# Layer 1's attention: the first two pairs' scores move among the context values, three weight units are rounded one by one, and two other units are split earlier

## The chip, the cores and the metric

One core of a Trainium2 chip runs the whole program. The metric is device time in microseconds of one execution. Engines: PE (matmuls), DVE, ACT and POOL (element work), SP (issues the weight loads). Each engine works through its own program in the order written and waits there at semaphores, so what is written behind a waiting instruction on the same engine waits with it.

## The reference, cut to what matters

Two transformer layers over 512 latent and 256 context tokens, width 1024, in fp32. Layer 1's mixer is a neighbourhood attention with 16 heads: each query sees a window of the latent grid with a relative position bias, and all context tokens.

```python
q, k, v = [to_heads(t, C_HEADS) for t in jnp.split(hl @ w_in, 3, axis=-1)]
qc, kc, vc = [to_heads(t, C_HEADS) for t in jnp.split(hc @ w_in, 3, axis=-1)]
s = jnp.where(col_ok, q_seg @ k_seg * scale + bias, NEG)
p = softmax(concat([s, q_seg @ kc * scale]))
o = p_loc @ v_seg + p_ctx @ vc
yl = from_heads(o) @ w_out
```

## The kernel before, in words

**Weights.** All weight matrices come in units of 128 x 1024 numbers, in one fixed order, through rings of three. For each unit SP loads `w_raw`, ACT rounds it to `w_hi` (`feed`, L855), and POOL or DVE takes the rest, `w_lo = w_raw - w_hi` (`low_part`, L537); a table `by_dve` says which. PE then makes three products (hi·hi, hi·lo, lo·hi) for each unit, in `fm_unit` (L1746) or `tm_product` (L1773). The rounding and the split are here called hi and lo of a unit. Where an engine does its hi or lo stands in its own program, at a call of `feed(unit)`, which does all units up to that one. In layer 1 the units are, in order: `qk1` (16, projections of queries and keys), `v1L` (8, values of the latent tokens), `v1C` (8, the same weights for the context values, with lo by DVE), `out1L` (8, output projection, lo by POOL).

**Attention of layer 1.** It goes over 32 pairs, each two heads at one tile of 128 queries; pairs 0 to 3 belong to query tile 0, pairs 4 to 7 to tile 1, and so on, and from pair 16 on the tiles come again for the other heads. For pair p: PE computes scores(p) (L1929) into PSUM banks of parity p; POOL has written bias(p), two halves (L806), into the one buffer `bias_m`; DVE adds scores and bias and takes the row maximum, max(p), two halves (L1359), and negates it, negm(p) (L1367); ACT takes exp(p), two halves (L957); PE transposes the probabilities, turns(p) (L1950), in two halves; ACT and DVE copy one half each out of PSUM, evac(p) (L946, L1377); PE makes values(p) (L1985). After each odd pair PE makes norms (L1997), ACT copies them (inverse, L965), DVE multiplies, and ACT and DVE round the result into `h_hi` and `h_lo` (L976, L1418).

PE's order is scores(p), turns(p-1), values(p-2), and norms when p is odd. DVE's order is max(p), negm(p), evac(p-1), so an evac is queued behind the next pair's maximum. ACT's order is evac(p-1), then for even p the inverse of an earlier pair, then exp(p), then for even p the rounding of an earlier pair. POOL's order is bias(p), each half only after the same half of max(p-1) has read the buffer, and for p below 4 a copy of value rows (L817).

**What lies around it.** PE puts scores(0) after the sixth of the eight `v1C` units, and scores(1) after all of them. ACT takes exp(0), copies both context value tiles out of PSUM (L1174), and then rounds `out1L` units 0, 1 and 2 in one go, before evac(0) and exp(1). POOL splits these units before bias(2), bias(4) and bias(6). ACT rounds the third `qk1` unit after squaring two context tiles (L844), POOL splits it after two row roots (L735, L737). The last `out1L` unit is split by POOL.

Of the kernel before, what the change touches and what calls it, by code (L numbers as in the profile page):

```python
# [238 lines left out]
def build(nc, a, out):  # L239
# [14 lines left out]
    def sp(name):  # L254
        return start[name]

    by_dve = [False] * n_units
    for name, n, step in (("fi0C", 2 * FT, 2), ("fo0C", FT, 1), ("v1C", KT, 1)):
        for u in range(sp(name) + step - 1, sp(name) + n, step):
            by_dve[u] = True  # L260
    by_dve[sp("v0")] = True
    low_no = [sum(x == by_dve[u] for x in by_dve[:u]) for u in range(n_units)]

    with ExitStack() as ctx:
# [452 lines left out]
        def _(pool):  # L717
# [7 lines left out]
            def feed(s):  # L725

                while fed[0] <= s:
                    if not by_dve[fed[0]]:
                        low_part(pool, fed[0])
                    fed[0] += 1  # L730
# [52 lines left out]
            feed(sp("qk1") + 1)  # L783
            for i in range(CT):
                post("fo0C", i)
            for i in range(CT):
                pre("mix1", LT + i)
            feed(sp("v1C") + KT - 1)
# [1 line left out]
            pool.memset(bias_m[:, 2 * P:4 * P], 0.0)  # L790
            split = lambda x: x.rearrange("p (b r c) -> p b r c", r=8, c=8)
            for p, (t, g, f) in enumerate(PAIRS[1]):
                if p % 2 == 0 and 0 < p <= 2 * RING:
                    feed(sp("out1L") + p // 2 - 1)

                if p == 0:
                    pool.wait_ge(rel_in, 16 * 32)
                for x in range(2):
                    if p:
                        pool.wait_ge(at_r, 2 * (PAIR0[1] + p - 1) + x + 1)  # L800
                    at = 0
                    for first, n in near_runs(t):
                        top = BIAS_RUN - 1 - 8 * (first - 2 * t + 2)
                        run = rel[:, g, 7 - (2 * f + x), top:top + 1]
                        run = bass.AP(run.tensor, run.offset, [list(run.ap[0]), [-8, n], [-BIAS_ROW, 8], [-1, 8]])
                        last = pool.tensor_tensor(split(bias_m[:, 4 * P * x + at:4 * P * x + at + CH * n]), run,  # L806
                                                  split(near_b[:, t, at:at + CH * n]), ALU.add)
                        at += CH * n
                    last.then_inc(at_b, 1)
                if p < 4:  # L810

                    if p == 0:
                        pool.wait_ge(pre_xs, PRE["mix1"] + NT)
                    pool.wait_ge(v_act, NT + LT)
                    u, rows = (2, 0, 3, 1)[p], slice(0, 64) if p % 2 == 0 else slice(64, P)
                    pool.wait_ge(at_b, 2 * (p + 1))
                    pool.tensor_copy(v_mix[rows, p // 2, :], c_v[rows, u, :]).then_inc(v_mixed, 1)  # L817
                    pool.wait_ge(v_mixed, p + 1)
            feed(sp("out1L") + 7)
            for i in range(3):  # L820
                post("out1L", i)
# [14 lines left out]
        def _(act):  # L836
# [96 lines left out]
                    for m in late_loads.get((name, j), ()):  # L933
                        mod_load(act, m)

            def attention(layer, meanwhile):

                pairs, q0, c0 = PAIRS[layer], PAIR0[layer], CHUNK0[layer]
                prob = (prob0, prob1)[layer]

                def evacuate(p):
                    m = min(s_cols(layer, p), 4 * P)
                    act.wait_ge(at_ta, q0 + p + 1)
                    if p >= 2:
                        act.wait_ge(at_o, 2 * (q0 + p - 1))
                    act.activation(turned_probs(layer, p)[:, 0, 0:m], ps(4, 0, m), ACT.Copy).then_inc(at_ea, 1)  # L946
                    if s_cols(layer, p) > m:
                        act.wait_ge(at_t5, fifths(layer, p))
                        act.activation(turned_probs(layer, p)[:, :, m:m + P],
                                       ps(4, 0, 2 * P).rearrange("p (x n) -> p x n", x=2), ACT.Copy).then_inc(at_e5, 1)  # L950

                def softmax(p):
                    n, c = s_cols(layer, p), c0 + p // 2
                    act.wait_ge(at_m, q0 + p + 1)
                    for x in range(2):
                        head = 2 * (p % 2) + x
                        act.activation(prob[:, p % 2, x, 0:n], prob[:, p % 2, x, 0:n], ACT.Exp,  # L957
                                       bias=negm[:, c % 2, head:head + 1], scale=SCALE if layer == 0 else 1.0,
                                       accum_out=rowsum[:, c % 2, head:head + 1]).then_inc(at_p, 1)

                def inverse_rows(c):
                    act.wait_ge(at_rr, 4 * (c0 + c + 1))
                    if c0 + c:
                        act.wait_ge(at_lo, c0 + c)
                    act.activation(mixed_out(layer), ps(6 + (c0 + c) % 2, 2 * P, 4 * P), ACT.Copy).then_inc(at_rc, 1)  # L965

                def high(c):
                    t, g, f = pairs[2 * c]
                    src = mixed_out(layer).rearrange("p (f n) -> p f n", f=2)
                    act.wait_ge(at_on, c0 + c + 1)  # L970
                    if layer == 0:
                        act.activation(h_hi[:, f:f + 2, t * P:(t + 1) * P], src, ACT.Copy).then_inc(at_hi, 1)
                        return
                    for i in range(2):
                        dst, order = group_out(layer, t, g, f + i)
                        last = act.activation(dst(h_hi), order(src[:, i]), ACT.Copy)  # L976
                    last.then_inc(at_hi, 1)

                n_pairs = len(pairs)
                for p in range(n_pairs + 3):  # L980
                    if 1 <= p <= n_pairs:
                        evacuate(p - 1)
                    if p % 2 == 0 and p >= 4:
                        inverse_rows(p // 2 - 2)
                    if p < n_pairs:
                        softmax(p)
                    if p == 0:
                        meanwhile()
                    if p % 2 == 1 and p < n_pairs and layer == 0:
                        c = c0 + p // 2  # L990
                        act.wait_ge(at_shift, c + 1)
                        act.activation(sm[:, c % 2, 1, :], sm[:, c % 2, 0, :], ACT.Exp).then_inc(at_sink, 1)
                    if p % 2 == 0 and p >= 4:
                        high(p // 2 - 2)
# [107 lines left out]
                for m in in0_later.get((i, 1), ()):  # L1102
                    mod_load(act, m)
            gate_store(0)
            attention(0, lambda: None)


            feed(sp("out0C"))
# [34 lines left out]
            feed(sp("qk1") + 1)  # L1143
            for i in range(CT):
                post_square("fo0C", i, FT)
            for i in range(CT):
                pre_square("mix1", LT + i, range(NT), (post_x, POST["fo0C"] + i + 1))


            feed(sp("qk1") + RING - 1)  # L1150
            for i in range(16):
                s = sp("qk1") + i
                feed(s + RING - 1)
# [17 lines left out]
            def layer1_values(name, tiles):  # L1171
                for i, t in enumerate(tiles):
                    wait_tm(act, name, i, KT)
                    act.activation(c_v[:, t, :], ps(tm_bank(name, i), 0, D), ACT.Copy).then_inc(v_act, 1)  # L1174
                feed(sp(name) + KT + RING - 1)

            feed(sp("v1C") + 1)
            layer1_values("v1L", L_TILES)
            feed(sp("v1C") + 7)
            attention(1, lambda: layer1_values("v1C", C_TILES))  # L1180
            feed(sp("out1L") + 7)
            for i in range(3):
                post_square("out1L", i, KT)
# [25 lines left out]
        def _(dve):  # L1209
# [486 lines left out]
                pre_low("mix1", i, mix1)  # L1696
            feed(sp("v1C") + KT - 1)
            attention(1)
            for i in range(3):
                post_norm("out1L", i, i, KT)  # L1700
                if i:
                    pre_scale("ffn1L", i - 1, L_TILES)
# [22 lines left out]
        def _(pe):  # L1725
# [179 lines left out]
                           tiles, two_halves(name), ready=lambda k: pe.wait_ge(ff_lo, f0 + k + 1), before=claim_tile(name),  # L1905
                           tail=tail)

            def attention(layer, start):

                pairs, q0, c0 = PAIRS[layer], PAIR0[layer], CHUNK0[layer]  # L1910
                prob = (prob0, prob1)[layer]
# [89 lines left out]
                    read_by((bank,), (at_on, c0 + c + 1))  # L2001

                n_pairs = len(pairs)
                for p in range(n_pairs + 2):
                    if p == 0:
                        start(lambda: scores(0))
                    elif p < n_pairs:
                        scores(p)
                    if 1 <= p <= n_pairs:
                        turns(p - 1)  # L2010
                    if p >= 2:
                        values(p - 2)
                        if p % 2 == 1:
                            norms(p // 2 - 1)
# [163 lines left out]
            gate_turn(0)  # L2178
            claim(7)
            keep_busy(7, 6)  # L2180
            attention(0, lambda first: first())


            pe.wait_ge(gl_lo, NT)
# [53 lines left out]
                read_by((b, b + 1), (v_act, NT + i + 1))  # L2238
            pe.wait_ge(fe1_act, 16)

            def context_values(first_scores):
                tm_product("v1C", KT, h_act, C_TILES, two_halves("v1C"), before=claim_tile("v1C"),
                           after=lambda k: first_scores() if k == 5 else None)
                for i in range(CT):
                    read_by((4 + 2 * i, 5 + 2 * i), (v_act, NT + LT + i + 1))

            attention(1, context_values)
            def out1_between(i, k):
                if (i, k) == (LT - 1, KT - RING):
                    read_by((0, 1), (post_n, POST["out1L"] + 1))  # L2250
# [41 lines left out]
```

## Time and profile before

| what | value |
|---|---|
| runs shown | 1710.32 us median of 3 (1709.58 to 1711.84) |
| the profiled execution's own time | 1710.0 us |
| its span, first to last instruction | 1708.2 us |
| PE busy | 1659.3 us, 97% of the span |
| VectorE (DVE), ACT, POOL busy | 744.8, 643.2, 684.6 us |
| mean granted TensorE clock | 0.996 of full |

The chain of work that ended last is PE for 89% of the span. So the place to look is where PE is idle, and what ended each idle stretch. In the rows below a timeline row is: start, length, engine, line, operation, tiles, shape, count of merged instructions, and in square brackets the idle time before it with what ended it.

### The profile page before, as it was taken

The page shows a single profiled execution, that of the slowest core. Times are in us where ns is not written, and L with a number is a line of the kernel's source. Part 1 is how long each engine was busy: PE and PEld are TensorE (multiplying, and loading weights), DVE is VectorE, ACT ScalarE, POOL GpSimd, SP SyncE. Part 2 cuts the span into 40 slices and gives each one's busy share as a digit, 9 for nine tenths or more (in the row PEclk, how much of TensorE's full clock was granted, in tenths as well). Part 3 has the DMA queues.
Part 4 walks back from the last instruction along what each step waited for, and adds up shares of the span by engine and source line. Part 5 has one row for each costly group of instructions (what it writes and reads, how often), then busy time and mean ns, then how long its engine had stood idle before and what let it go on. Part 6 is the DMA issues. An engine that isn't in the chain of part 4 may idle for free.

```text
span 1708.2 us, 25721 instructions
## 1 busy us (share of the span) xinstructions
PE 1659.3 (97%) x10146; PEld 1383.5 (81%) x10146; DVE 744.8 (44%) x1147; ACT 643.2 (38%) x1118; POOL 684.6 (40%) x453
## 2 busy tenths in 40 slices
PE   6999999998999999999999999999999999999997
PEld 4868886787887887879999878887888888888885
DVE  4836557717598644404655320016762441011103
ACT  4242126726422122223555442236763422222221
POOL 2311232048554545545641142325433544444443
PEclk9999999999999999999999999999999999999999
DMA  9742201034565655534666627342002442333331
GB/s 357 255 121 79 49 15 50 2 86 124 160 198 190 220 151 183 169 99 123 174 173 189 189 84 130 90 117 69 2 2 62 136 146 89 111 99 99 96 102 62
DMA packets 211987, 207.17 MB, mean 121 GB/s; under 512 B 16262, under 2 KB 180636, under 8 KB 211612
## 3 DMA queue, kind: packets, MB, share of 16 engines
q1 hardware_dynamic: 199208, 165.53, 32.3%
q10 hardware_dynamic: 12660, 39.99, 7.6%
q8 instruction: 82, 1.34, 0.3%
q14 instruction: 37, 0.30, 0.1%
HBM read 203.37 MB, written 2.13 MB: 120 GB/s over the span
## 4 chain that ended last, share of the span: by engine, by line
PE 89%; DVE 3%; issue 2%; POOL 2%; ACT 2%; DMA 1%; SPq 0%; DVEq 0%; POOLq 0%; ACTq 0%
PE ps L1746 45%; PE ps L1773 26%; PE ps L1929 3%; PE ps L1985 3%; PE ps L2044 3%; PE ps L1950 3%; POOL w_lo L537 2%; PE ps L1863 1%; PE ps L1824 1%; PE ps L1997 1%; ACT w_hi L855 1%; PE ps L2025 1%; DVE full L1257 1%; DMA mod_early<-in_w_mod 1%; ACT prob L957 1%
## 5 line engine op out<-in xcount | busy, mean ns | idle before, releaser
L537 POOL TENSOR_TENSOR w_lo<-w_raw,w_hi 128x1024 fp32r<-128x1024 f32 (+1 forms) x220 | 561.1, 2553 | 850.3 <-ACT w_hi L855 850.1
L1746 PE MATMUL ps<-h_hi,w_hi 128*128 128x512 f32 (+1 forms) x1488 | 496.0, 352 | 5.2 <-POOL w_lo L537 5.1
L1746 PE MATMUL ps<-h_hi,w_lo 128*128 128x512 f32 (+1 forms) x1488 | 491.6, 349 | 0.0
L1746 PE MATMUL ps<-h_lo,w_hi 128*128 128x512 f32 (+1 forms) x1488 | 490.6, 348 | 0.0
L855 ACT ACTIVATE w_hi<-w_raw 128x1024 fp32r<-128x1024 f32 (+1 forms) x273 | 286.6, 1051 | 329.4 <-PE ps L1773 282.4
L1746 PEld LDWEIGHTS ps<-h_hi,w_hi 128*128 128x128 f32 x1488 | 269.6, 189 | 49.0 <-issue 12.8
L1746 PEld LDWEIGHTS ps<-h_hi,w_lo 128*128 128x128 f32 x1488 | 269.3, 189 | 36.4
L1746 PEld LDWEIGHTS ps<-h_lo,w_hi 128*128 128x128 f32 x1488 | 269.3, 189 | 35.9
L537 DVE TENSOR_TENSOR w_lo<-w_raw,w_hi 128x1024 fp32r<-128x1024 f32 x53 | 69.7, 1316 | 195.4 <-ACT w_hi L855 195.4
L1327 DVE TENSOR_TENSOR hid_f<-silu_g,ps 128x512 f32<-128x512 f32 (+1 forms) x66 | 39.3, 595 | 253.4 <-PE ps L1746 252.9
L1773 PE MATMUL ps<-w_hi,hid_hi 128*128 128x512 f32 x440 | 136.1, 390 | 1.5 <-POOL w_lo L537 1.0
L1773 PE MATMUL ps<-w_hi,hid_lo 128*128 128x512 f32 x440 | 135.5, 389 | 0.0
L1773 PE MATMUL ps<-w_lo,hid_hi 128*128 128x512 f32 x440 | 135.5, 389 | 0.0
L928 ACT ACTIVATE hid_hi<-hid_f 128x512 fp32r<-128x512 f32 (+1 forms) x66 | 37.0, 560 | 240.9 <-DVE hid_f L1327 240.9
L1773 PEld LDWEIGHTS ps<-w_hi,hid_hi 128*128 128x128 f32 x440 | 82.2, 188 | 20.3 <-issue 2.2
L1773 PEld LDWEIGHTS ps<-w_lo,hid_hi 128*128 128x128 f32 x440 | 82.6, 188 | 17.2
L1773 PEld LDWEIGHTS ps<-w_hi,hid_lo 128*128 128x128 f32 x440 | 82.6, 188 | 17.1
L922 ACT ACTIVATE silu_g<-ps 128x512 f32<-128x512 f32 (+1 forms) x66 | 34.6, 524 | 145.0 <-PE ps L1746 144.7
L957 ACT ACTIVATE prob<-prob,negm 128x512 f32<-128x512 f32 (+2 forms) x112 | 78.2, 699 | 28.0 <-DVE negm L1367 19.1
L1773 PE MATMUL ps<-w_hi,h_hi 128*128 128x512 f32 x256 | 80.0, 394 | 3.3 <-POOL w_lo L537 3.3
L1773 PE MATMUL ps<-w_lo,h_hi 128*128 128x512 f32 x256 | 78.9, 390 | 0.0
L1773 PE MATMUL ps<-w_hi,h_lo 128*128 128x512 f32 x256 | 78.9, 389 | 0.0
(228 smaller groups left out, 1916.4 us busy)
## 6 DMA issues: line engine op xcount, KB each, us to landing
w_raw<-in_w_ffn_in SPq DMA_DIRECT2D x132, 512.0 KB, 3.9
w_raw<-in_w_ffn_out SPq DMA_DIRECT2D x66, 512.0 KB, 3.6
mod_raw<-in_w_mod ACTq DMA_DIRECT2D x42, 512.0 KB, 4.6
w_raw<-in_na_w_in SPq DMA_DIRECT2D x32, 512.0 KB, 3.8
mod_early<-in_w_mod SPq DMA_DIRECT2D x30, 512.0 KB, 10.5
full<-in_w_mod ACTq DMA_DIRECT2D x15, 512.0 KB, 5.3
w_raw<-in_ab_w_in SPq DMA_DIRECT2D x18, 256.0 KB, 7.5
w_raw<-in_ab_w_in SPq DMA_DIRECT2D x9, 512.0 KB, 4.3
```

Of the source, the lines that this page charges most:

```text
L537: eng.tensor_tensor(w_lo[:, u % RING, 0:width], w_raw[:, u % RAW, 0:width], w_hi[:, u % RING, 0:width].bitcast(F32), ALU.subtract).then_in ...
L855: act.activation(w_hi[:, u % RING, 0:width], w_raw[:, u % RAW, 0:width], ACT.Copy).then_inc(w_hi_done, 1)
L922: act.activation(silu_g[:, f % 2, 0:width], ps(2 * (f % 2), 0, width), ACT.Silu)\
L928: act.activation(hid_hi[:, j * width:(j + 1) * width], hid_f[:, f % 2, 0:width], ACT.Copy)\
L957: act.activation(prob[:, p % 2, x, 0:n], prob[:, p % 2, x, 0:n], ACT.Exp, bias=negm[:, c % 2, head:head + 1], scale=SCALE if layer == 0 el ...
L1327: dve.tensor_tensor(hid_f[:, f % 2, 0:width], silu_g[:, f % 2, 0:width], ps(2 * (f % 2) + 1, 0, width), ALU.mult).then_inc(ff_full, 1)
L1746: mm = pe.matmul(o[0], sta(x, o), mov(y, o), start=first and n == 0, stop=last and n == 2)
L1773: mm = pe.matmul(o, act(x, k, t), w[y][:, c:c + n], start=k == 0 and (x, y) == ("hi", "hi") and first_in_bank(name, i, c), stop=k == n_uni ...
L1929: mm = pe.matmul(ps(scores_bank(layer, p, x), at, at + width), q, kk[:, col:col + width], start=at % 512 == 0, stop=i == len(runs[x]) - 1, ...
L1950: mm = pe.transpose(ps(4 + x, j * P, (j + 1) * P), probs(p, x, j), ident[:])
L1985: mm = pe.matmul(ps(bank, at, at + P, 64 * x, 64 * x + 64), value_tile(p, x, j), turned_probs(layer, p)[:, x, j * P:(j + 1) * P], start=j ...
L2044: mm = pe.matmul(place(t), h_act(x, k, t), w[y][:, at:at + width], start=k == 0 and (x, y) == ("hi", "hi") and (first or t in (0, 3)), sto ...
```

## The change

Four edits in the program. PE: scores(0) now follows the fifth `v1C` unit and scores(1) the sixth; the last two units are then done tile by tile (`tail=2`), and the loop's own scores start with pair 2. ACT: exp(0) and exp(1) come first, then the two copies of context values, then the loop; `out1L` units 0, 1, 2 are rounded one by one after exp(2), exp(4), exp(6). POOL: the splits of these units move from before bias(2), bias(4), bias(6) to behind them. ACT and POOL take the third `qk1` unit before the squares and roots of the context tiles' next norm, and DVE splits the last `out1L` unit, after the attention. Layer 0's calls only get new arguments, with the same order of work.

```diff
+    by_dve[sp("out1L") + KT - 1] = True
...
@@ gpsimd
             for i in range(CT):
                 post("fo0C", i)
+            feed(sp("qk1") + RING - 1)
             for i in range(CT):
                 pre("mix1", LT + i)
...
             for p, (t, g, f) in enumerate(PAIRS[1]):
-                if p % 2 == 0 and 0 < p <= 2 * RING:
-                    feed(sp("out1L") + p // 2 - 1)
...
                     pool.wait_ge(v_mixed, p + 1)
+                if p % 2 == 0 and 0 < p <= 2 * RING:
+                    feed(sp("out1L") + p // 2 - 1)
@@ scalar
+                for p in range(early):
+                    softmax(p)
+                meanwhile()
                 for p in range(n_pairs + 3):
...
-                    if p < n_pairs:
+                    if early <= p < n_pairs:
                         softmax(p)
-                    if p == 0:
-                        meanwhile()
+                    if layer == 1 and p % 2 == 0 and 0 < p <= 2 * RING:
+                        feed(sp("out1L") + p // 2 - 1)
...
+            feed(sp("qk1") + RING - 1)
             for i in range(CT):
                 pre_square("mix1", LT + i, range(NT), (post_x, POST["fo0C"] + i + 1))
-            feed(sp("qk1") + RING - 1)
...
-                feed(sp(name) + KT + RING - 1)
...
-            attention(1, lambda: layer1_values("v1C", C_TILES))
+            attention(1, 2, lambda: layer1_values("v1C", C_TILES))
@@ vector
             attention(1)
+            feed(sp("out1L") + KT - 1)
@@ tensor
+                start(scores)
                 for p in range(n_pairs + 2):
-                    if p == 0:
-                        start(lambda: scores(0))
-                    elif p < n_pairs:
+                    if early <= p < n_pairs:
                         scores(p)
...
-                           after=lambda k: first_scores() if k == 5 else None)
+                           after=lambda k: scores(k - 4) if 4 <= k < 6 else None, tail=2)
```

## Rows read from the trace of the kernel before

**Rows 1.** The page's first line.

```profile
span 1708.2 us, 25721 instructions
```

**Rows 2.** Timeline of PE at the attention's start: the stall, then the settled pace.

```profile
1162.95 1.13 PE L1929 MATMUL ps<-c_k,c_q 64*128 64x256 f32 x8
1164.01 1.09 PE L1950 MATMUL ps<-ident,prob 128*128 128x128 f32 x8
1165.04 1.13 PE L1929 MATMUL ps<-c_k,c_q 64*128 64x256 f32 x8
1168.44 1.57 PE L1950 MATMUL ps<-ident,prob 128*128 128x128 f32 x8 [2.27 <-ACT prob L957]
...
1175.34 0.61 PE L1997 MATMUL ps<-ident,sm 128*64 128x128 f32 x8
1175.88 1.25 PE L1929 MATMUL ps<-c_k,c_q 64*128 64x192 f32 x12
1177.05 1.09 PE L1950 MATMUL ps<-ident,prob 128*128 128x128 f32 x8
1178.08 1.09 PE L1985 MATMUL ps<-prob_t,c_v 128*64 128x128 f32 x16
1179.10 1.24 PE L1929 MATMUL ps<-c_k,c_q 64*128 64x192 f32 x12
```

**Rows 3.** Timeline of DVE there: a maximum, and negm twice.

```profile
1158.73 0.21 DVE L1367 TENSOR_SCALAR negm<-raw_max 128x2 f32<-128x2 f32 x1
...
1164.11 0.69 DVE L1359 CUSTOM_DVE_ANT_0 prob<-ps,bias_m 128x512 f32<-128x512 f32 x1 [5.17 <-PE ps L1929]
...
1165.46 2.08 DVE L1367 TENSOR_SCALAR negm<-raw_max 128x2 f32<-128x2 f32 x1
```

**Rows 4.** Timeline of POOL there: a split, and biases of tiles 0 and 1.

```profile
1165.16 2.35 POOL L537 TENSOR_TENSOR w_lo<-w_raw,w_hi 128x1024 fp32r<-128x1024 f32 x1 [4.43 <-ACT w_hi L855]
1167.48 1.30 POOL L806 TENSOR_TENSOR bias_m<-rel,near_b 128x256 f32<-128x256 f32 x2
...
1174.92 1.59 POOL L806 TENSOR_TENSOR bias_m<-rel,near_b 128x192 f32<-128x192 f32 x4
```

**Rows 5.** Timeline of ACT there: three roundings, an exp, an evac, an inverse.

```profile
1163.98 2.94 ACT L855 ACTIVATE w_hi<-w_raw 128x1024 fp32r<-128x1024 f32 x3
...
1167.57 0.72 ACT L957 ACTIVATE prob<-prob,negm 128x512 f32<-128x512 f32 x1 [0.17 <-DVE negm L1367]
...
1177.75 0.60 ACT L946 ACTIVATE prob_t<-ps 128x512 f32<-128x512 f32 x1 [0.70 <-PE ps L1950]
1178.24 0.38 ACT L965 ACTIVATE on<-ps 128x256 f32<-128x256 f32 x1
```

**Rows 6.** Windows: length, busy (instructions) of PE, PEld, DVE, ACT, POOL; PEclk, DMA, GB/s.

```profile
386.00:392.00 6.00, 3.69 (x17) 2.73 (x16) 5.24 (x4) 4.26 (x8) 5.83 (x5) 1.00 0.27 77
...
1169.46:1172.86 3.40, 3.40 (x24) 2.57 (x23) 1.25 (x5) 1.79 (x5) 3.11 (x5) 0.50 0.28 112
...
1329.89:1333.28 3.39, 3.39 (x13) 3.03 (x14) 2.99 (x6) 2.77 (x6) 2.05 (x1) 0.50 0.03 5
```

**Rows 7.** Timelines around the third projection unit: ACT, then POOL, then PE.

```profile
982.36 0.19 ACT L844 ACTIVATION_READ_ACCUMULATOR junk<-ps 128x1 f32 x1
...
989.64 1.04 ACT L855 ACTIVATE w_hi<-w_raw 128x1024 fp32r<-128x1024 f32 x1
...
983.58 0.55 POOL L737 TENSOR_TENSOR rs_post<-ms_post,half_neg 128x1 f32<-128x1 f32 x1
...
993.81 0.47 PE L1746 MATMUL ps<-h_hi,w_hi 128*128 128x512 f32 x1 [1.53 <-POOL w_lo L537]
```

**Rows 8.** Timelines around the last output unit (POOL, PE), and a split by DVE.

```profile
1303.66 2.37 POOL L537 TENSOR_TENSOR w_lo<-w_raw,w_hi 128x1024 fp32r<-128x1024 f32 x1 [3.04 <-ACT w_hi L855]
...
1306.18 0.70 PE L1773 MATMUL ps<-w_hi,h_hi 128*128 128x512 f32 x2 [1.03 <-POOL w_lo L537]
...
1154.76 1.23 DVE L537 TENSOR_TENSOR w_lo<-w_raw,w_hi 128x1024 fp32r<-128x1024 f32 x1 [1.49 <-ACT w_hi L855]
```

More of the change, by code:

```diff
@@ L934, in ffn_in, with attention @@
                         mod_load(act, m)
-            def attention(layer, meanwhile):
+            def attention(layer, early, meanwhile):
                 pairs, q0, c0 = PAIRS[layer], PAIR0[layer], CHUNK0[layer]
@@ L1104, in _ @@
             gate_store(0)
-            attention(0, lambda: None)
+            attention(0, 1, lambda: None)
             feed(sp("out0C"))
@@ L1906, in ffn_out, with attention @@
                            tail=tail)
-            def attention(layer, start):
+            def attention(layer, early, start):
                 pairs, q0, c0 = PAIRS[layer], PAIR0[layer], CHUNK0[layer]
@@ L2180, in _ @@
             keep_busy(7, 6)
-            attention(0, lambda first: first())
+            attention(0, 1, lambda scores: scores(0))
             pe.wait_ge(gl_lo, NT)
@@ L2239, in _, with context_values @@
             pe.wait_ge(fe1_act, 16)
-            def context_values(first_scores):
+            def context_values(scores):
                 tm_product("v1C", KT, h_act, C_TILES, two_halves("v1C"), before=claim_tile("v1C"),
-                           after=lambda k: first_scores() if k == 5 else None)
+                           after=lambda k: scores(k - 4) if 4 <= k < 6 else None, tail=2)
                 for i in range(CT):
                     read_by((4 + 2 * i, 5 + 2 * i), (v_act, NT + LT + i + 1))
-            attention(1, context_values)
+            attention(1, 2, context_values)
             def out1_between(i, k):
```

## The prediction

> **What bounds the kernel now.** The page comes first: PE is busy nearly all of the 1708.2 us span [rows 1], so time can only be won or lost where PE idles or runs at a lower clock. The view of PE's waits names those places, and the timelines show what each engine did there. Three matter here.
>
> At the attention's start PE finishes scores(2) and then idles 2.27 us ahead of turns(1), waiting for ACT's exp(1) [rows 2]. DVE shows why exp(1) is late: negm(1) takes 2.08 us where negm(0) takes 0.21 [rows 3], and it ends just as POOL's 2.35 us split of `out1L` unit 0 ends [rows 4]. That split sits there because ACT had just rounded three units in one go, 2.94 us, ahead of evac(0) and exp(1) [rows 5]. Behind the stall the granted clock is 0.50, the 1.2 GHz level, for 3.40 us, in which PE is busy throughout [rows 6]; at the full level this work is half as long, so it costs 1.70 us. From there on PE's groups follow each other without idle time [rows 2].
>
> The second place is the third `qk1` unit: PE idles 1.53 us for POOL's split, whose rounding came only at 989.64, behind the squarings [rows 7]. The third is the last `out1L` unit: PE idles 1.03 us for a split that takes POOL 2.37 us [rows 8].
>
> **The change part by part.**
>
> *First pairs' scores.* scores(0) moves one unit ahead and scores(1) two, and nothing is added on PE. exp(0) and exp(1) are then done before the last context values are, so turns(0), scores(2), turns(1), values(0) can run back to back: evac(0) no longer waits behind three roundings. The 2.27 us and the 1.70 us of low clock go. One more change between kinds of matmul costs some tenth of a microsecond, which I leave out. The tile order of the last two units holds their ring slots one tile longer; no unit waits for these slots before pair 2.
>
> *Third projection unit.* The ACT squares of `fo0C` end at 982.55 and POOL's roots at 984.13 [rows 7], so the rounding can end near 983.6 and the split, 2.37 us [rows 8], near 986.5, well before PE wants it at 992.28 (993.81 less 1.53). The 1.53 us go. The roots that are now behind this split serve context tiles that PE turns only after the fourth unit, so that cover is several units deep. Were it gone, they could be late by at most one split, 2.4 us.
>
> *Last output unit.* DVE's split takes 1.23 us against POOL's 2.37 [rows 8], from 1303.66 to 1304.89, before the 1305.15 at which PE stopped. DVE has only finished the attention, so it stands idle there, and the 1.03 us go.
>
> *Roundings one by one, splits behind the bias.* This is the part that costs. Before, POOL's splits of units 1 and 2 had their roundings ready. Now ACT rounds unit 0 only after exp(2), and POOL, after bias(2), waits for it. **bias(3) is queued behind that wait and that split**, max(3) needs bias(3), and exp(3) and turns(3) need max(3). I work this out from the start of scores(2), called 0:
>
> - max(2) starts at 1.16 (1162.95 to 1164.11), negm(2) 1.35 later (1164.11 to 1165.46) and takes 0.21 [rows 2, 3]; POOL runs nothing beside it. With 0.03 to hand over, exp(2) starts at 2.75.
> - Two halves of 0.72 end at 4.19 [rows 5]. The rounding alone takes 1.04 [rows 7]: 5.23. For ACT's handover to POOL I take 0.15; the rounding before ended near 1164.96, a third of 2.94 after 1163.98, and POOL began at 1165.16, so it lies between 0 and 0.2 [rows 4, 5].
> - The split takes 2.35: 7.73. The first half of bias(3), half of 1.30, ends at 8.38 [rows 4]; handed over in 0.15, max(3) starts at 8.53.
> - 1.35 + 0.21 + 0.03 later, at 10.12, exp(3) starts, and turns(3) can start 0.87 after that (1167.57 to 1168.44 [rows 2, 5]): **10.99**.
>
> PE's own work from 0 to turns(3), by start-to-start times [rows 2]: scores(2), scores(3) 1.06 each, turns(1), turns(2) 1.03 each, values(0), values(1) 1.02 each, norms 0.54, scores(4) 1.17: 7.93. So PE idles 3.1 us, and 0.2 more between the halves, since exp's second half comes 0.72 after the first and four transposes take 0.52: **3.3 us**.
>
> The same follows at pairs 4 to 5. From the start of turns(3): evac(3) can start after 0.70, the inverse 0.49 later takes 0.38 [rows 5], and exp(4) starts at about 1.6; DVE, which has max(4) behind max(3) and evac(2), gets there at nearly the same time. Then 1.44 + 1.04 + 0.15 + 2.35 end the split at 6.58. Bias(5) takes 0.80 a half [rows 4]; its second half, handed over, starts its maximum at 8.32, and from there it is 0.73 + 0.21 + 0.03 to exp(5), 9.29, and 0.87 to turns(5): 10.16. PE's work to there is 0.2 + 1.03 + 1.02 + 1.17 + 1.03 + 1.02 + 0.54 + 1.17 = 7.18. PE idles 3.0 + 0.2 = **3.2 us**, and again **3.2 us** from turns(5) to turns(7) with unit 2. After that POOL has no split left. SP's loads of units 3 to 5 now wait for the later splits, but PE takes the first of these units only after all 32 pairs. Together 9.7 us. The bounds: if ACT's rounding or POOL's handover were hidden in part, each stall could lose about 0.4; if the maxima, evacs and inverses queue more tightly than I set them, it could gain as much: 8.5 to 11.
>
> *The clock after these stalls.* The trace has no such stall, so I bound it. A PE stall of 2.31 us (386 to 392) left the clock at 1.00, while the one of 2.27 us at this place and a 3.41 us idle stretch before 1329.89 were each followed by 0.50 for about 3.4 us [rows 6]. My stalls of 3.2 lie nearest the last one, so I take it that the clock falls. After turns(3) and turns(5) most of that is absorbed, since PE has 3 us to spare before the next stall; only the transposes ahead of the next evac count, 0.4 us each at most. After turns(7) it counts in full: 1.7. Sum 2.5, bounds 0 and 3 x 1.7 = 5.1.
>
> By the Trainium skill, page "TensorE: Matmul & The Clock Gate", Part 1, the low clock is the default and sustained activity releases it, so idle time takes it back. By that rule alone every one of the three stalls would be followed by the 1.2 GHz level, as in the sum; the 386 to 392 window does not agree, so the trace leaves room for fewer.
>
> **Sum**, against the profiled execution's 1710.0 us (1.8 around its span): 1710.0 - 2.27 - 1.70 - 1.53 - 1.03 = 1703.5; + 9.7 + 2.5 = 1715.7. The profiled execution stands 0.3 below the median of the runs shown, so I predict **1716.0**.
>
> **The rivals.**
>
> *Stalls, but no low clock after them.* For it: the 2.31 us stall without one. Then 1703.5 + 9.7 + 0.3 = 1713.5.
>
> *Faster: the splits are covered.* One mechanism: bias(3), bias(5) and bias(7) reach `bias_m` before DVE wants them, so none of the three stalls forms and only the gains stay: 1703.5 + 0.3 = 1703.8. It decides at one point: POOL must begin the split so early that it and half a bias are done 1.16 us after scores(3) starts, at 3.11 + 1.16 = 4.3 after scores(2); that is a start at 1.2. Against it: exp(2), ahead of the rounding on ACT, only starts at 2.75. It would need ACT to round elsewhere than the diff says.
>
> *Worse.* DVE's evac(2) and evac(4) are queued behind the late maxima, and if they too run into PE's next groups, each stall grows by up to 1.3, the length of a maximum: 1716 + 4 = 1720.
>
> *It does not do what it says:* only the first stall forms, because the lateness it leaves lets POOL catch up: 1703.8 + 3.3 + 1.7 = 1708.8. Against it: the chain from turns(3) to turns(5) is by itself 3 us longer than PE's work.
>
> **How the numbers follow.** Chances: forecast 0.52, no low clock 0.23, worse 0.08, faster 0.11, first stall only 0.06. 0.2%, 3.4 us, is about what a measurement of this kernel can tell from no change; the median of before is 1710.3, so slower begins at 1713.7 and faster at 1706.9. Slower: 0.52 + 0.08 and 0.10 of the no-clock case, which lies on the border: 0.70. Same: the other 0.13 and the 0.06: 0.19. Faster: 0.11. The range reaches from 1711.7, the no-clock case with the low clock of 1329.89, 1.7 us, gone too, to 1720; outside lie the faster case, the first-stall case and a little above. The forecast's own range is 1713.5 to 1719.
>
> **What would show it.** Right: PE's waits list three stalls of some 3 us at turns (L1950) for exp (L957), pairs 3, 5, 7, some 10 us apart, with DVE's maximum (L1359) waiting for POOL's `bias_m` ahead of them and POOL's split for ACT's `w_hi`; no stall at turns(1), and none at the two units. Wrong: a bias written in time, splits (L537) before exp(2), or PE busy all through 1165 to 1205.

## The result, and the profile after

| | before | after |
|---|---|---|
| median of 20 runs each | 1710.61 us (1708.92 to 1714.19) | 1715.57 us (1712.57 to 1718.32) |
| the profiled execution's own time | 1710.0 us | 1716.9 us |
| its span | 1708.2 us | 1715.1 us |
| PE busy | 1659.3 us | 1664.9 us |

The ratio of the times is 1.0026, with an interval of 1.0019 to 1.0033: the changed kernel is slower by 5.0 us. The three stalls that the prediction set up are there. In the changed file the line numbers differ by one to three: turns is L1953, exp L958, the maximum L1361, bias L805, ACT's rounding L856, the split L538.

The page's first line, and the row of PE's waits (total us, times, longest) for the attention:

```profile
span 1715.1 us, 25722 instructions
```

```profile
PE ps L1953 <- ACT prob L958: 8.4, 5, 3.3
```

The timeline of PE at the attention's start, against [rows 2]: the stall at turns(1) is gone, and PE now idles ahead of turns(3), turns(5) and turns(7).

```profile
1165.27 1.14 PE L1932 MATMUL ps<-c_k,c_q 64*128 64x256 f32 x8
...
1171.39 0.61 PE L2000 MATMUL ps<-ident,sm 128*64 128x128 f32 x8
1171.93 1.24 PE L1932 MATMUL ps<-c_k,c_q 64*128 64x192 f32 x12
1176.51 1.63 PE L1953 MATMUL ps<-ident,prob 128*128 128x128 f32 x8 [3.33 <-ACT prob L958]
...
1186.73 1.36 PE L1953 MATMUL ps<-ident,prob 128*128 128x128 f32 x8 [1.43 <-ACT prob L958]
...
1197.07 1.71 PE L1953 MATMUL ps<-ident,prob 128*128 128x128 f32 x8 [3.12 <-ACT prob L958]
```

Why turns(3) is late is read backwards over three engines. ACT's timeline: exp(2), the rounding of `out1L` unit 0 right behind its second half, and exp(3), which waits for DVE's negm.

```profile
1168.19 0.72 ACT L958 ACTIVATE prob<-prob,negm 128x512 f32<-128x512 f32 x1 [0.57 <-DVE negm L1369]
...
1169.62 1.04 ACT L856 ACTIVATE w_hi<-w_raw 128x1024 fp32r<-128x1024 f32 x1
...
1175.64 0.72 ACT L958 ACTIVATE prob<-prob,negm 128x512 f32<-128x512 f32 x1 [4.50 <-DVE negm L1369]
```

POOL's timeline: three splits, each after idling for `w_hi`, and bias(3) behind the first.

```profile
1170.79 2.35 POOL L538 TENSOR_TENSOR w_lo<-w_raw,w_hi 128x1024 fp32r<-128x1024 f32 x1 [8.63 <-ACT w_hi L856]
1173.10 1.31 POOL L805 TENSOR_TENSOR bias_m<-rel,near_b 128x256 f32<-128x256 f32 x2
...
1180.87 2.35 POOL L538 TENSOR_TENSOR w_lo<-w_raw,w_hi 128x1024 fp32r<-128x1024 f32 x1 [3.62 <-ACT w_hi L856]
...
1190.89 2.36 POOL L538 TENSOR_TENSOR w_lo<-w_raw,w_hi 128x1024 fp32r<-128x1024 f32 x1 [4.35 <-ACT w_hi L856]
```

DVE's timeline: max(2), then max(3), max(5) and max(7), each after some 5 us of waiting for POOL's `bias_m`.

```profile
1166.64 0.69 DVE L1361 CUSTOM_DVE_ANT_0 prob<-ps,bias_m 128x512 f32<-128x512 f32 x1 [0.57 <-PE ps L1932]
...
1173.95 0.69 DVE L1361 CUSTOM_DVE_ANT_0 prob<-ps,bias_m 128x512 f32<-128x512 f32 x1 [5.14 <-POOL bias_m L805]
...
1184.17 0.69 DVE L1361 CUSTOM_DVE_ANT_0 prob<-ps,bias_m 128x512 f32<-128x512 f32 x1 [4.89 <-POOL bias_m L805]
...
1194.55 0.69 DVE L1361 CUSTOM_DVE_ANT_0 prob<-ps,bias_m 128x512 f32<-128x512 f32 x1 [5.25 <-POOL bias_m L805]
```

So the chain is: ACT's rounding, POOL's wait, POOL's split, bias, maximum, exp, turns. POOL's 8.63 us of idling cost nothing by themselves; what costs is the bias queued behind them.

The two units did what they should [rows 7, 8]. Timelines of POOL, DVE and PE: the third `qk1` unit's split, the last `out1L` unit's split by DVE, and PE entering that unit with no idle time in brackets. PE's list of waits has none at the third `qk1` unit either.

```profile
986.06 2.39 POOL L538 TENSOR_TENSOR w_lo<-w_raw,w_hi 128x1024 fp32r<-128x1024 f32 x1
```

```profile
1311.71 1.23 DVE L538 TENSOR_TENSOR w_lo<-w_raw,w_hi 128x1024 fp32r<-128x1024 f32 x1 [26.59 <-ACT w_hi L856]
```

```profile
1313.08 0.70 PE L1776 MATMUL ps<-w_hi,h_hi 128*128 128x512 f32 x2
```

Windows of the changed kernel (length, busy time and instructions of PE, PEld, DVE, ACT, POOL, then PEclk, DMA share, GB/s), against [rows 6]. Five stretches have 0.50, the 1.2 GHz level:

```profile
92.02:95.43 3.41, 3.41 (x11) 2.68 (x11) 2.08 (x4) 0.00 (x0) 0.00 (x0) 0.50 0.62 162
392.40:395.80 3.40, 3.40 (x12) 2.60 (x11) 3.17 (x2) 0.36 (x1) 3.23 (x3) 0.50 0.52 155
1177.46:1180.87 3.41, 3.41 (x25) 2.75 (x25) 1.79 (x6) 3.15 (x8) 0.00 (x1) 0.50 0.00 0
1197.94:1201.35 3.41, 3.41 (x24) 2.75 (x25) 1.85 (x6) 2.61 (x8) 1.60 (x4) 0.50 0.03 7
1337.89:1341.29 3.40, 3.40 (x10) 2.69 (x9) 1.77 (x5) 1.53 (x5) 2.49 (x1) 0.50 0.02 5
```

The 1.43 us stall, ahead of turns(5), is followed by the full clock:

```profile
1186.73:1190.13 3.40, 3.35 (x36) 2.75 (x36) 2.53 (x9) 3.31 (x9) 0.00 (x0) 1.00 0.00 0
```

And the kernel before, at the same places as the first two:

```profile
92.02:95.43 3.41, 3.41 (x20) 2.95 (x21) 1.82 (x3) 0.00 (x0) 0.00 (x0) 1.00 0.54 146
389.30:392.70 3.40, 3.40 (x18) 2.85 (x19) 2.64 (x3) 0.96 (x2) 3.30 (x3) 1.00 0.54 159
```

The first two lie long before anything that the change touches, so the profiled spans can't simply be subtracted: the first alone is 1.70 us of work that took 3.41. Landmarks on PE's timeline show how much of the 6.9 us belongs to the change; first three rows of after, then the same work in before.

```profile
887.84 0.36 PE L1749 MATMUL ps<-h_hi,w_hi 128*128 128x256 f32 x1 [0.17 <-POOL w_lo L538]
...
1210.96 0.61 PE L2000 MATMUL ps<-ident,sm 128*64 128x128 f32 x8
...
1336.64 1.09 PE L1866 MATMUL ps<-ident,xs 128*128 128x128 f32 x8 [3.42 <-DVE xs L1219]
```

```profile
885.88 0.36 PE L1746 MATMUL ps<-h_hi,w_hi 128*128 128x256 f32 x1
...
1202.87 0.60 PE L1997 MATMUL ps<-ident,sm 128*64 128x128 f32 x8
...
1329.77 1.91 PE L1863 MATMUL ps<-ident,xs 128*128 128x128 f32 x8 [3.41 <-DVE xs L1217]
```

With the first norms, 1175.34 before [rows 2] and 1171.39 after, as a fourth landmark, the later kernel stands at +1.96, -3.95, +8.09 and +6.87 us (in the order of time). The differences are a ledger:

| stretch | measured | predicted |
|---|---|---|
| up to 885.88, not touched by the change | +1.96 | 0 |
| to the first norms: third `qk1` unit, stall and low clock at turns(1) | -5.91 | -1.53 - 2.27 - 1.70 = -5.50 |
| to the norms at 1202.87: the new stalls and the clock after them | +12.04 | 9.7 + 2.5 = +12.2 |
| to 1329.77: last `out1L` unit | -1.22 | -1.03 |

The last three add up to +4.9 us, close to the 5.0 us between the medians. In these two profiles the change gains 7.1 us and gives back 12.0.

### The profile page after: what moved, and what is told of

The parts are those of the page before. It is cut to its first block, busy times and chain, and to the rows that moved or that the text cites. A ratio compares the mean times of both kernels' runs of the same rounds, so it can differ in the third digit from the quotient of the medians.

```text
span 1715.1 us, 25722 instructions
## 1 busy us (share of the span) xinstructions
PE 1664.9 (97%) x10146; PEld 1387.4 (81%) x10146; DVE 747.0 (44%) x1148; ACT 642.6 (37%) x1118; POOL 682.1 (40%) x452
## 4 chain that ended last, share of the span: by engine, by line
PE 87%; POOL 3%; issue 3%; DVE 3%; ACT 3%; DMA 1%; SPq 0%; DVEq 0%; POOLq 0%; ACTq 0%
PE ps L1749 43%; PE ps L1776 26%; PE ps L2046 3%; PE ps L1932 3%; PE ps L1988 3%; POOL w_lo L538 3%; PE ps L1953 2%; ACT w_hi L856 1%; PE ps L1827 1%; PE ps L1866 1%; DVE prob L1361 1%; PE ps L2027 1%; ACT prob L958 1%; PE ps L2000 1%; DMA mod_early<-in_w_mod 1%
## 5 line engine op out<-in xcount | busy, mean ns | idle before, releaser
L538 POOL TENSOR_TENSOR w_lo<-w_raw,w_hi 128x1024 fp32r<-128x1024 f32 (+1 forms) x219 | 559.1, 2555 | 859.0 <-ACT w_hi L856 859.0
L856 ACT ACTIVATE w_hi<-w_raw 128x1024 fp32r<-128x1024 f32 (+1 forms) x273 | 286.8, 1051 | 329.0 <-PE ps L1776 286.5
L538 DVE TENSOR_TENSOR w_lo<-w_raw,w_hi 128x1024 fp32r<-128x1024 f32 x54 | 72.1, 1336 | 220.9 <-ACT w_hi L856 220.9
L958 ACT ACTIVATE prob<-prob,negm 128x512 f32<-128x512 f32 (+2 forms) x112 | 78.2, 699 | 36.8 <-DVE negm L1369 27.8
```

What stands on the lines that cost most here:

```text
L538: eng.tensor_tensor(w_lo[:, u % RING, 0:width], w_raw[:, u % RAW, 0:width], w_hi[:, u % RING, 0:width].bitcast(F32), ALU.subtract).then_in ...
L856: act.activation(w_hi[:, u % RING, 0:width], w_raw[:, u % RAW, 0:width], ACT.Copy).then_inc(w_hi_done, 1)
```

## The experiments

The theory (A in the expectations) is the prediction's: the bias is late because it is queued on POOL behind the wait for the rounding and behind the split. Unless said otherwise an edit is made to the changed kernel; medians are set against runs of the kernel before on the same chip.

**later_splits**: the splits go to where their roundings have long been done.

```diff
-                if p % 2 == 0 and 0 < p <= 2 * RING:
-                    feed(sp("out1L") + p // 2 - 1)
+                if p % 2 == 0 and 4 <= p <= 2 * RING + 2:
+                    feed(sp("out1L") + p // 2 - 2)
```

> The changed kernel, but POOL splits the three output units behind the biases of pairs 4, 6 and 8 instead of 2, 4 and 6; ACT's order is untouched. Theory A (the biases of pairs 3, 5, 7 are queued on POOL behind the wait for ACT's rounding and behind the split): each rounding is two pairs old when POOL comes to it, POOL does not wait, and the three stalls at turns(3), turns(5), turns(7) go; with the 1.7 us of half clock behind the last one, that is 1703.8 us, ratio to before about 0.996. Theory B (the roundings themselves, which now stand on ACT between an exp and the next evac, hold the attention up): nothing changes, about 1715.6 us, and the stalls stay.

Measured: 1704.95 us, ratio 0.9953 (0.994 to 0.9967). The three stalls are gone with ACT's order untouched, so the theory holds and its rival falls. One stall of 0.69 us was not expected. Timelines of PE, POOL and DVE:

```profile
1181.54 1.36 PE L1953 MATMUL ps<-ident,prob 128*128 128x128 f32 x8 [0.69 <-ACT prob L958]
```

```profile
1176.55 2.40 POOL L538 TENSOR_TENSOR w_lo<-w_raw,w_hi 128x1024 fp32r<-128x1024 f32 x1
```

```profile
1176.35 2.75 DVE L1420 TENSOR_TENSOR h_lo<-on,h_hi 128x128 fp32r<-128x128 f32 x2
```

DVE's two remainders (the `h_lo` of the mixed rows) take 2.75 us where the same pair took 0.55 in the changed kernel (at 1186.34), and they end at 1179.10, just after the split (1176.55 + 2.40 = 1178.95). The next maximum is queued behind them.

**wait_only**: as later_splits, with the wait for the rounding put back where the change has it, and no split there.

```diff
+                if p % 2 == 0 and 0 < p <= 2 * RING:
+                    pool.wait_ge(w_hi_done, sp("out1L") + p // 2)
```

> As the kernel with the splits two pairs later, but POOL still waits behind the biases of pairs 2, 4 and 6 for the rounding, with nothing to split there. This parts the wait from the split's 2.35 us. Theory A: the bias of pair 3 starts 2.35 us sooner than in the changed kernel, so the first stall shrinks from 3.33 to about 1.0 and the others from 3.2 to about 0.8; in all 2.6 us of stalls and no half clock, 1706.4 us. Theory B: as the changed kernel, 1715.6 us. If the wait did all the harm and the split none, the stalls would stay at 3.2 each.

Measured: 1712.38 us, ratio 1.0002 (0.9991 to 1.0013): a miss, some 5 us more than expected (6.0 us by the times, of which 1.1 is the kernel before itself, 1711.75 in these runs for 1710.61). The first stall came out as worked out, but the others were longer, and even pairs stalled too. The profiled execution is the slowest of the eleven, 1716.63 us. Timelines of PE (the first three of six stalls), POOL and DVE:

```profile
1176.28 1.36 PE L1955 MATMUL ps<-ident,prob 128*128 128x128 f32 x8 [1.02 <-ACT prob L960]
1180.26 1.36 PE L1955 MATMUL ps<-ident,prob 128*128 128x128 f32 x8 [0.42 <-ACT prob L960]
1185.49 1.36 PE L1955 MATMUL ps<-ident,prob 128*128 128x128 f32 x8 [1.23 <-ACT prob L960]
```

```profile
1176.98 2.36 POOL L538 TENSOR_TENSOR w_lo<-w_raw,w_hi 128x1024 fp32r<-128x1024 f32 x1
```

```profile
1177.90 1.46 DVE L1371 TENSOR_SCALAR negm<-raw_max 128x2 f32<-128x2 f32 x1
```

The first moved split now lay beside negm(4), which took 1.46 us where 0.17 is usual and ended as the split did; the other two lay beside DVE's remainders, which took 2.71 and 2.75 us. So this run mixed the price of the wait with that of a split beside DVE; wait_clean, below, parts them.

**one_go**: the early scores stay, but the three roundings are again done in one go ahead of evac(0), and the splits stand ahead of the biases, as before.

```diff
@@ gpsimd
+                if p % 2 == 0 and 0 < p <= 2 * RING:
+                    feed(sp("out1L") + p // 2 - 1)
                 if p == 0:
...
-                if p % 2 == 0 and 0 < p <= 2 * RING:
-                    feed(sp("out1L") + p // 2 - 1)
@@ scalar
-                    if layer == 1 and p % 2 == 0 and 0 < p <= 2 * RING:
-                        feed(sp("out1L") + p // 2 - 1)
...
+                feed(sp(name) + KT + RING - 1)
```

> The changed kernel with the old roundings and splits: ACT rounds the three output units in one go behind the two copies of context values, POOL splits before the biases of pairs 2, 4 and 6. Only the early scores and the two sooner units are left of the change. Theory A: ACT's roundings, 2.94 us, stand ahead of evac(0), so turns(1) waits about 2.5 us for its PSUM bank, as long as the 2.27 us before, perhaps with half clock behind it; the early scores gain nothing by themselves, and the time is that of before less 2.6 us for the two units, 1707.5 to 1708. Rival: the early scores alone are worth the stall and the low clock, 4 us, and the time is about 1703.8.

Measured: 1708.96 us, ratio 0.9984 (0.9975 to 0.9993). The early scores gain nothing while the three roundings stand in ACT's queue: evac(0) is late instead of exp(1). Timelines of ACT and PE:

```profile
1164.33 2.94 ACT L856 ACTIVATE w_hi<-w_raw 128x1024 fp32r<-128x1024 f32 x3
```

```profile
1167.90 1.06 PE L1952 MATMUL ps<-ident,prob 128*128 128x128 f32 x8 [2.59 <-ACT prob_t L947]
```

**sooner_units**: the kernel before with the two earlier splits alone.

```diff
+    by_dve[sp("out1L") + KT - 1] = True
...
+            feed(sp("qk1") + RING - 1)
...
+            feed(sp("out1L") + KT - 1)
```

> The kernel before with two edits of the change alone: the third projection unit rounded and split ahead of the squares and roots, the last output unit split by DVE. Theory: the idle stretches of 1.53 and 1.03 us go and nothing comes in their place, 1707.8 us, ratio 0.9985. Rival: the row roots that now stand behind POOL's split, and DVE's additions that run beside it, make the context tiles late at their turning, and the 1.5 us come back there: 1709.3 us.

Measured: 1708.27 us, ratio 0.9976 (0.9964 to 0.9988). Both idle stretches are gone; their 1.53 + 1.03 us would be 0.9985, inside the interval. The stall at turns(1) has its old length, but what followed it differs from before. PE's timeline, then windows at the stall in layer 0 and at this one:

```profile
1166.18 1.36 PE L1954 MATMUL ps<-ident,prob 128*128 128x128 f32 x8 [2.27 <-ACT prob L959]
```

```profile
390.18:393.58 3.40, 3.40 (x12) 2.72 (x11) 3.01 (x2) 0.53 (x1) 3.23 (x3) 0.50 0.53 163
1166.20:1169.60 3.40, 3.35 (x33) 2.40 (x33) 2.14 (x7) 2.76 (x7) 3.06 (x5) 1.00 0.50 159
```

Here the clock stayed at 1.00 after the 2.27 us and fell after the other stall, the reverse of the profile of before [rows 6].

**odd_splits**: the splits follow bias(5), bias(7) and bias(9), so that DVE's next remainder comes after each split and not beside it.

```diff
-                if p % 2 == 0 and 0 < p <= 2 * RING:
-                    feed(sp("out1L") + p // 2 - 1)
+                if p % 2 == 1 and 5 <= p <= 2 * RING + 3:
+                    feed(sp("out1L") + (p - 5) // 2)
```

> The changed kernel with POOL's three splits behind the biases of pairs 5, 7 and 9. Theory A: POOL neither waits nor stands in the way of a bias, so there is no stall at turns(3), (5), (7). With the splits behind even pairs, DVE's 0.55 us remainder of the mixed rows (two groups, two inputs each) took 2.75 us beside a split and one stall of 0.69 us was left; behind odd pairs that remainder is done before the split begins, and no stall over 0.3 us should be left in the attention: 6.5 us less than before, ratio 0.996 or a little under. Rival: a split beside any pair's maximum costs some half a microsecond wherever it stands, so stalls of 0.5 to 0.7 us show up at other pairs.

Measured: 1705.95 us, ratio 0.9969 (0.9957 to 0.9981). The row of PE's waits for exp, which read 8.4 us in the changed kernel:

```profile
PE ps L1953 <- ACT prob L958: 0.5, 2, 0.3
```

So what the change lost came from where the splits and their wait stand. The 0.69 us stall of later_splits went too; the expected 0.996 lies inside the interval.

**wait_clean**: the wait as in wait_only, with the splits far away, after bias(13), bias(15) and bias(17).

```diff
+                if p % 2 == 1 and 13 <= p <= 2 * RING + 11:
+                    feed(sp("out1L") + (p - 13) // 2)
                 if p % 2 == 0 and 0 < p <= 2 * RING:
-                    feed(sp("out1L") + p // 2 - 1)
+                    pool.wait_ge(w_hi_done, sp("out1L") + p // 2)
```

> Again the wait without the split, behind the biases of pairs 2, 4 and 6, but with the splits themselves far away, behind the biases of pairs 13, 15 and 17. In the first try the moved splits held DVE's negm(4) for 1.46 us and its remainder for 2.71, and stalls at pairs 4, 6 and 8 came on top. Theory A: only the three stalls of the wait stay, 1.0 at turns(3) and about 0.8 at turns(5) and turns(7), with 0.3 between the halves each: 3.4 us, so 3.1 us less than before, ratio 0.998. Rival: if the stalls at the even pairs came from the wait itself, they stay, and the time is that of before.

Measured: 1709.83 us, ratio 0.9989 (0.998 to 0.9998). PE's timeline has just three stalls in the attention's start, none at an even pair:

```profile
1172.55 1.36 PE L1955 MATMUL ps<-ident,prob 128*128 128x128 f32 x8 [1.03 <-ACT prob L960]
...
1180.47 1.36 PE L1955 MATMUL ps<-ident,prob 128*128 128x128 f32 x8 [0.70 <-ACT prob L960]
...
1188.50 1.36 PE L1955 MATMUL ps<-ident,prob 128*128 128x128 f32 x8 [0.81 <-ACT prob L960]
```

The wait alone costs 1.03 of the first stall's 3.33 us; the other 2.30 is nearly the split's length, 2.35. The stalls at even pairs in wait_only thus came from where its splits lay. The three stalls with the gap of some 0.3 us between the halves of each make 3.4 us, and against odd_splits, which differs in the wait and in where the splits lie, the medians stand 3.9 us apart. Against the kernel before, the run gained 1.0 us by the medians where 3.1 was expected, and the expected 0.998 is the very end of the interval; this remainder was not traced.

**no_early**: odd_splits with PE's order of scores and ACT's order of exps as before.

```diff
-            attention(1, 2, lambda: layer1_values("v1C", C_TILES))
+            attention(1, 1, lambda: layer1_values("v1C", C_TILES))
...
-                            after=lambda k: scores(k - 4) if 4 <= k < 6 else None, tail=2)
+                            after=lambda k: scores(0) if k == 5 else None)
...
-            attention(1, 2, context_values)
+            attention(1, 1, context_values)
```

> The kernel with the splits behind pairs 5, 7 and 9, but PE's scores and ACT's exps in the order of before: scores(0) behind the sixth unit, scores(1) behind the last. It shows what the early scores are worth once the roundings stand one by one. Theory A: exp(1) now waits for nothing but its own scores, max(1) starts 1.16 us after scores(1), and turns(1) waits about 0.45 us, 0.2 more between its halves: 5.9 us less than before, ratio 0.9965. Rival: the early scores carry the gain; then turns(1) stalls about 2.3 us as before, with or without half clock, and the time is 2.6 to 4.3 us less than before.

Measured: 1703.27 us, ratio 0.9959 (0.9945 to 0.9973). PE's timeline shows what the early scores had covered:

```profile
1169.02 1.36 PE L1953 MATMUL ps<-ident,prob 128*128 128x128 f32 x8 [0.39 <-ACT prob L958]
```

That is 0.4 us, and the medians of odd_splits and no_early can't tell it from nothing, since their intervals overlap. The first pairs' scores, the edit that the change is named after, are worth little once the three roundings are parted and the splits stand later. Which of the two ended the stall at turns(1) no run parts: before, the roundings stood ahead of exp(1) on ACT [rows 5], and the first split lay beside negm(1) [rows 3, 4]. later_splits, odd_splits and no_early are each faster than both kernels; which of them is fastest stays open.

## Why the prediction was right

**Direction and size.** 1716.0 was forecast and 1715.57 measured, 0.43 apart. From the medians the change cost 5.0 us where the prediction had 5.7 (1716.0 less 1710.3); the ratio's interval is 3.3 to 5.6 us, so the sum was, if anything, a little high. A hit as close as 0.43 us is in part luck: the changed kernel's runs lie between 1712.57 and 1718.32, and two terms missed in opposite directions, as told below.

**The chain.** The working runs from max(2) at 1.16 to turns(3) at 10.99, 9.83 us. Measured: 1166.64 to 1176.51, 9.87. Its parts: exp(2) 1.55 after max(2) (predicted 1.59); the split 2.60 after exp(2) began (1.44 + 1.04 + 0.15 = 2.63); max(3) 3.16 after the split began (2.35 + 0.65 + 0.15 = 3.15); exp(3) 1.69 after that (1.59), as negm took 0.31 where 0.21 was assumed; turns(3) 0.87 later, as predicted. PE's own work came to 7.91 us (1176.51 less 3.33 less 1165.27) for 7.93. The stall in brackets, 3.33, is to be set against 3.1 and not 3.3, since the gap between the halves lies behind it: max(2) began 1.37 us after scores(2) where 1.16 was taken. The gap shows in the row of turns(5), 1.36 us long where turns that do not wait take 1.09 [rows 2]. From turns(3) to turns(5) it took 10.22 us and to turns(7) 10.34, for 10.16.

**The three stalls and the clock.** The second stall was 1.43 where 3.0 was worked out ahead of the halves, and that is no failure of the chain: PE ran for 3.41 us at 1.2 GHz right after turns(3), did 1.70 us less work in that time, and so had less time left to wait. 1.43 + 1.70 = 3.13. The prediction had this as "PE has 3 us to spare before the next stall" but wrote the stall down at its full length. After turns(5) the clock stayed up; after turns(7) it fell, and those 1.70 us count in full. Stalls and clock together are 12.04 for 12.2 predicted, but not term by term. Counted as the prediction counts, with the second stall at 3.13 and three gaps of some 0.3 us, the stalls come to 10.4 for 9.7, and the clock to 1.70 for 2.5: the 0.8 us for transposes ahead of an evac did not show, as turns(3) to turns(5), with the low clock, took 10.22 us and turns(5) to turns(7), without it, 10.34. That these two misses cancel is luck.

By the Trainium skill, page "TensorE: Matmul & The Clock Gate", Part 1, the low clock is the default and sustained activity lifts it. The two 3 us stalls agree with that, each followed by 0.50. That every stall would then bring the low clock is the prediction's own step from that rule, and the trace does not bear it out: the 1.43 us stall was followed by 1.00. And the 2.27 us stall, followed by 0.50 in before and by 1.00 in sooner_units, shows that the length of a stall did not settle it here.

**Gains.** All three are there: -5.91 up to the first norms for 5.50, -1.22 at the last unit for 1.03. sooner_units shows the two units by themselves. Of the extra 0.4 of the first, 0.29 is the gap between the halves of turns(1), which the prediction's gain left out. PEld, the loading of PE's fixed operand, shows it in the kernel before:

```profile
1169.14 0.47 PEld L1950 LDWEIGHTS ps<-ident,prob 128*128 128x128 f32 x4 [0.29 <-ACT prob L957]
```

The term that was least secure is the 1.70 us of low clock after turns(1). It was read from one profile as a property of the place, but neither sooner_units (2.27 us stall) nor one_go (2.59 us) shows a low stretch after it. How often the runs of before have it isn't known.

**The rivals.** "Splits covered" asked for a split that starts 1.2 us after scores(2); it started 5.5 after (1170.79 less 1165.27). Its time of 1703.8 was reached, with 1703 to 1706 us, by the three versions that move the splits. "No low clock", "only the first stall" and "worse" are contradicted by the rows above in this execution. Neither the roots behind the third unit's split nor the two-tile tail made PE wait.

**What was missed.** The prediction read DVE's 2.08 us negm [rows 3] and saw that it ended with POOL's split, but drew no rule from it. For want of that rule wait_only's expectation came out some 5 us too low.

## What to carry to other kernels

Where each engine has a queue written by hand, price an early wait by what stands behind it: a split that PE needed some 110 us later (1170.79 to 1283.59) held a bias for which DVE was idle already. Put such filler work where its inputs have been ready for a while and behind the work with a near due time; that alone turned this change from 0.26% slower to 0.3 to 0.5% faster. And before a low-clock stretch goes into a sum, look whether other profiles of the same stall have it.

## What the runs showed of the hardware

**POOL's split, which reads two SBUF tiles, holds some DVE operations until it ends.** negm took 1.46 us beside a split (wait_only) for 0.17 alone, two remainders 2.75 (later_splits) for 0.55. It also happened in the changed kernel, at the third `qk1` unit, whose split runs from 986.06 to 988.45. DVE's timeline there:

```profile
986.54 2.99 DVE L603 TENSOR_TENSOR x_res<-x_res,full 128x1024 f32<-128x1024 f32 x1
...
991.05 1.23 DVE L603 TENSOR_TENSOR x_res<-x_res,full 128x1024 f32<-128x1024 f32 x1
```

The same addition takes 2.99 us beside the split and 1.23 alone; PE had other work, so nothing was lost. DVE's maxima, which read PSUM, were not held: in later_splits a maximum at 1170.99 took its 0.69 us beside a split. By the Trainium skill, page "SBUF — State Buffer", section "SBUF: two separate sides", DVE and GpSimd share a pair of ports that one of them holds for a whole instruction, which covers a DVE operation with two SBUF inputs against a GpSimd one that reads SBUF. The remainders and the addition agree with it. negm, whose row names one input tile, was held too, and no run here shows why.

**The same stall is not always followed by a low clock.** A stall of 2.31 us in layer 0, before anything that the change touches, left the clock at 1.00 in six of the nine profiles, that of before among them, and at 0.50 in three: after, sooner_units and odd_splits. Each low stretch costs up to 1.70 us, so three of them would make the 5 us by which runs of one kernel differ (1708.92 to 1714.19), an estimate that the clock on record for each run supports: of 22 runs of the kernel before on one chip, the five with a mean granted clock of 0.996 average 1710.3 us, the twelve with 0.994 1712.6. What decides whether the clock falls stays open.
